# A second expert layer gathered and combined by one-hot products, its pairs of 32 slots mixed among those of 64

**Trace summary.** How to read it: one execution, slowest core, us unless ns; L and a number is a source line. 1 busy time by engine, 2 the same in 40 slices (tenths; PEclk the granted TensorE clock), 3 DMA queues, 4 the chain that set the end, 5 groups by cost and what they waited for, 6 DMA issues and landing times. The chain is left out here.

```text
span 3185.8 us, 44029 instructions
## 1 busy us (share of the span) xinstructions
PE 2647.9 (83%) x17438; PEld 1840.2 (58%) x17438; DVE 1182.5 (37%) x1846; ACT 844.7 (27%) x1250; POOL 244.1 (8%) x214
## 2 busy tenths in 40 slices
PE   5787599999997599598764557999889989989798
PEld 4666443344342486343222226988549989887698
DVE  2444632211112624411110026438645454445443
ACT  1141111111111223111100005426524344334442
POOL 0000200221003110100110020000100000000000
PEclk7898699999998799699887778999999999999899
DMA  8824699999987334699999975533325344341551
GB/s 326 318 91 180 273 392 426 398 364 411 423 362 318 147 99 179 245 385 422 407 425 415 425 294 225 198 110 134 132 93 225 145 186 196 119 167 55 198 198 73
DMA packets 124505, 810.85 MB, mean 255 GB/s; under 512 B 31784, under 2 KB 33448, under 8 KB 71976
## 3 DMA queue, kind: packets, MB, share of 16 engines
q1 hardware_dynamic: 90648, 718.88, 56.3%
q0 software_dynamic: 19168, 53.65, 4.4%
q10 hardware_dynamic: 14512, 35.89, 2.9%
HBM read 762.12 MB, written 56.84 MB: 257 GB/s over the span
## 5 line engine op out<-in xcount | busy, mean ns | idle before, releaser
L2391 PE MATMUL psum<-second_x_hi,ffn_up_hi 128*128 128x256 f32 x1408 | 402.2, 286 | 22.1 <-DVE ffn_up_lo L2500 22.1
L2391 PE MATMUL psum<-second_x_lo,ffn_up_hi 128*128 128x256 f32 x1408 | 401.6, 285 | 0.0
L2391 PE MATMUL psum<-second_x_hi,ffn_up_lo 128*128 128x256 f32 x1408 | 401.4, 285 | 0.0
L1585 PE MATMUL psum<-experts_ahead_ring_up,moe_cols 128*64 128x512 f32 x1568 | 360.6, 614 | 34.5 <-issue 34.4
L1949 DVE TENSOR_TENSOR experts_gated<-experts_silu,psum 128x256 f32<-128x256 f32 (+1 forms) x93 | 34.1, 366 | 693.5 <-ACT experts_silu L1735 693.5
L2391 PEld LDWEIGHTS psum<-second_x_hi,ffn_up_hi 128*128 128x128 f32 x1408 | 273.6, 194 | 25.0 <-DVE ffn_up_lo L2500 23.6
L1592 PE MATMUL psum<-experts_ahead_ring_up,moe_cols 128*32 128x256 f32 x2432 | 178.0, 444 | 117.1 <-issue 116.6
L2391 PEld LDWEIGHTS psum<-second_x_lo,ffn_up_hi 128*128 128x128 f32 x1408 | 273.6, 194 | 1.4
L2391 PEld LDWEIGHTS psum<-second_x_hi,ffn_up_lo 128*128 128x128 f32 x1408 | 273.5, 194 | 0.0
L1585 PEld LDWEIGHTS psum<-experts_ahead_ring_up,moe_cols 128*64 128x64 f32 x1568 | 115.1, 141 | 245.8 <-issue 245.0
L2468 DVE TENSOR_TENSOR ffn_up_lo<-second_ring_up,ffn_up_hi 128x4096 fp32r<-128x4096 f32 x40 | 177.0, 4426 | 110.3 <-ACT ffn_up_hi L2428 110.3
(11 more groups left out here) (518 smaller groups left out, 4413.9 us busy)
## 6 DMA issues: line engine op xcount, KB each, us to landing
experts_ahead_ring_up<-in_experts SPq DMA_DIRECT2D x130, 2048.0 KB
experts_ahead_ring_down<-in_experts SPq DMA_DIRECT2D x130, 1024.0 KB
second_ring_up<-in_ffn SPq DMA_DIRECT2D x44, 2048.0 KB, 9.2
second_ring_down<-in_ffn SPq DMA_DIRECT2D x44, 1024.0 KB
results<-experts_y ACTq DMA_DIRECT2D x49, 512.0 KB
second_ring_up<-in_attn_w_qkv SPq DMA_DIRECT2D x9, 2048.0 KB
results<-ab_zeros SPq DMA_DIRECT2D x32, 512.0 KB
ab_ahead_ab_in_w<-in_w_mod SPq DMA_DIRECT2D x6, 2048.0 KB
```

The lines of the kernel that those rows point to most:

```text
L1585: last = nc.tensor.matmul(psum[64 * e:64 * e + 64, bank, :], x[:, k, 64 * e:64 * e + 64], w[:, k, :, :].rearrange("p a n -> p (a n)"), sta ...
L2391: last = nc.tensor.matmul(psum[:, 2 * m + kind, 0:LAT], w[:, j, k, at], h[:, k, :], start=k == 0 and which == 0, stop=k == KD - 1 and whic ...
```

**Old kernel.**

| what | value |
|---|---|
| median of three runs | 3181.65 us (3179.26 to 3190.05) |
| the profiled execution, own time | 3187.65 us |
| its span in the profile | 3185.8 us |
| TensorE busy (matmul) in the span | 2647.9 us, 83% |
| VectorE, ScalarE, GpSimd busy | 1182.5, 844.7, 244.1 us |
| mean granted TensorE clock | 0.909 |
| read from and written to memory | 762.12 and 56.84 MB |
| expert weights, both layers | 130 loads of 2048 KB and 130 of 1024 KB |

**Reference program.**

```python
def moe_ffn(h, w_router, e_bias, w_gate, w_up, w_down, s_gate, s_up, s_down):
    scores = jax.nn.sigmoid((h @ w_router).astype(jnp.float32))
    _, idx = lax.top_k(scores + e_bias.astype(jnp.float32), TOP_K)
    wts = jnp.take_along_axis(scores, idx, axis=-1)
    wts = wts / wts.sum(-1, keepdims=True) * ROUTE_SCALE
    ...
        a = jax.nn.silu(xb @ w_gate[e]) * (xb @ w_up[e])
        return a @ w_down[e]
    ...
    routed = jnp.zeros((n_tok + 1, d), h.dtype).at[slot_tok].add(y)[:n_tok]
    shared = (jax.nn.silu(h @ s_gate) * (h @ s_up)) @ s_down
    return routed + shared
# and around it, in the layer
    x = layer_norm(DN_ALPHA * x + g2 * ff_lat, ln2_g[l], ln2_b[l])
```

**Modification.** In the second layer tokens no longer pass through memory. VectorE builds for each job a one-hot matrix of tokens by slots (hot) by comparing the slot numbers with the place of each token. TensorE multiplies the token rows, split into a high and a low part in fp32r, by that matrix and gets the gathered columns, for two units at a time (turn). The share of each slot is a product with the same matrix, and it is applied in the gate. The matrix, transposed, carries the results of a job back to the tokens: combine adds them in four PSUM banks that stay open from the shared expert's down product to the last job. The residual and the norm stand at the end of the same stage. The routing is computed anew for this, without lists of tokens. Both shared tiles come first; then pairs 0 to 3 with 64 slots, the two times 32 further slots of pairs 2 and 3, five pairs of 64, seven times one pair of 64 and two of 32, and two pairs of 32. The first weight loads are issued in the stage that computes the token rows. The first layer is unchanged. The core of the diff:

```diff
--- before.py
+++ after.py
+class ResidentPlan:
...
+        pieces_of = [pieces for n, pieces in CLASSES[1] for _ in range(n)]
+        caps = [sum(pieces) for pieces in pieces_of for _ in range(2)]
+        self.caps = np.array(caps)
+        wide = [("full", p, 0) for p in range(N_EXPERTS // 2) if pieces_of[p] == (64,)]
+        both = [("full", p, 0) for p in range(N_EXPERTS // 2) if pieces_of[p] == (64, 32)]
+        slim = [("third", p, 0) for p in range(N_EXPERTS // 2) if pieces_of[p] == (32,)]
+        assert len(wide) + len(both) + len(slim) == N_EXPERTS // 2 and len(both) % 2 == 0
+        first = [job for job in wide if job[1] < KEPT // 2]
+        rest = wide[len(first):]
+        alone = len(rest) - (len(slim) // 2 - 1)
+        mixed = [job for n, job in enumerate(rest[alone:]) for job in (job, *slim[2 * n:2 * n + 2])]
+        routed = first + both + [("third", p, 64) for _, p, _ in both] + rest[0:alone] + mixed + slim[-2:]
+        self.routed = routed
+        pairs = list(dict.fromkeys(p for _, p, _ in routed))
+        self.items = [SHARED] + [2 * p + e for p in pairs for e in range(2)]
...
+        self.jobs = [("shared", (0,)) for _ in range(self.tiles)] + [(kind, (item_of[2 * p], item_of[2 * p + 1])) for kind, p, _ in routed]
...
+        self.group_of = [u // 2 for u in self.unit_of]
...
+def resident_experts_stage(nc, name, psum, ident, ring, cols, inputs, h_hi, h_lo, acc, x, vector_rows):
...
+    turn_at = {}
+    for g, first in enumerate(group_first):
+        if g >= 1:
+            turn_at[first - 2], turn_at[first - 1] = (g, 0), (g, 1)
...
+            sp.wait_ge(order_known, 1)
+            for _, kind, item in loads:
+                if kind == "up":
+                    if item >= ring.up_depth:
+                        sp.wait_ge(ups, plan.last_use[item - ring.up_depth] + 1)
+                    ring.load_up(sp, item, place(item))
+                else:
+                    sp.wait_ge(downs, plan.last_use[item - ring.down_depth] + 1)
+                    ring.load_down(sp, item, place(item))
+            sp.wait_ge(ups, plan.last_use[vec_item] + 1)
+            for v in (2, 0, 1):
+                sp.dma_start(vec[:, v, :], rows_of(vector_rows[v])).then_inc(vec_loaded, 16)
...
+        def gather_operands(i, t):
+            kind = routed[i][0]
+            if kind == "full":
+                return hot[:, slot_of[i], t, :]
+            return hot[:, slot_of[i], t, :].rearrange("p (e h s) -> p e h s", e=2, h=2)[:, :, 0, :]
+        def gather_parts(g):
+            group = plan.groups[g]
+            kinds = {routed[i][0] for i in group}
+            span = slice(slot_of[group[0]], slot_of[group[-1]] + 1)
+            if kinds == {"full"} and len(group) == 2:
+                return [(0, 256, lambda t: hot[:, span, t, :])]
+            if kinds == {"third"}:
+                return [(0, 64 * len(group), lambda t: hot[:, span, t, :].rearrange("p j (e h s) -> p j e h s", e=2, h=2)[:, :, :, 0, :])]
+            return [(plan.column(i), P if routed[i][0] == "full" else 64, lambda t, i=i: gather_operands(i, t)) for i in group]
...
+            def shares_of_slots(slot, shares):
+                for t in range(tok_tiles):
+                    last = nc.tensor.matmul(psum[:, TURN, 0:2], hot_f32[:, slot, t, :], shares(t), start=t == 0, stop=t == tok_tiles - 1)
+                return last
...
+            def turn_hot(slot):
+                for t in range(tok_tiles):
+                    last = nc.tensor.transpose(psum[:, TURN, 256 + t * P:256 + (t + 1) * P], hot_f32[:, slot, t, :], ident[:])
+                return last
+            def turn(g, half):
+                for k in range(4 * half, 4 * half + 4):
+                    bank = psum[:, DOWN + k % 4 // 2, k % 2 * 256:k % 2 * 256 + 256]
+                    for at, width, operand in gather_parts(g):
+                        terms = [(part, t) for t in range(tok_tiles) for part in (h_hi, h_lo)]
+                        for which, (part, t) in enumerate(terms):
+                            last = nc.tensor.matmul(bank[:, at:at + width], part[:, t, k * P:(k + 1) * P], operand(t), start=which == 0, stop=which == len(terms) - 1)
+                last.then_inc(turned, 1)
+            def combine(kind, place, at=0, closes=False):
+                for t in range(tok_tiles):
+                    for half in range(2):
+                        to = hot_t[:, place, half if kind != "full" else 0, t * P:(t + 1) * P]
+                        first = half * BANK if kind == "full" else at
+                        for part in (y_hi, y_lo):
+                            last = nc.tensor.matmul(psum[:, SUMS + 2 * t + half, :], to, part[:, first:first + BANK], start=False, stop=closes and part is y_lo)
+                return last
...
+            for i in range(n_routed + 1):
+                j = n_shared + i
+                if i < n_routed:
+                    kind = routed[i][0]
+                    wait_up(j)
+                    pe.wait_ge(turned_out, 4 * (plan.group_of[i] + 1))
+                    up_product(kind, cols[(plan.group_of[i] + 1) % 2][:, :, plan.column(i):plan.column(i) + (P if kind == "full" else 64)], jobs[j][1]).then_inc(ups, 1)
+                pe.wait_ge(prepared_out, i + 1)
+                pe.wait_ge(gates_out, min(j, n_jobs))
+                if i + 1 < n_routed:
+                    pe.wait_ge(hot_ready, i + 2)
+                    pair = routed[i + 1][1]
+                    last = shares_of_slots(slot_of[i + 1], lambda t: share[:, t, 2 * pair:2 * pair + 2])
+                if 1 <= i <= n_routed:
+                    last = turn_hot(slot_of[i - 1])
+                if i <= n_routed:
+                    last.then_inc(prepared, 1)
+                if i == owners_at + 1:
+                    pe.wait_ge(rest_known, 1)
+                if i >= 2:
+                    pe.wait_ge(y_his, i - 1)
+                    pe.wait_ge(y_los, i - 1)
+                if i in turn_at:
+                    g, half = turn_at[i]
+                    pe.wait_ge(hot_ready, plan.groups[g][-1] + 1)
+                    pe.wait_ge(turned_out, 4 * g + 2 * half)
+                    turn(g, half)
+                if i >= 2:
+                    combine(routed[i - 2][0], i % 2).then_inc(combined, 1)
+                if 1 <= i <= n_routed:
+                    if i in turn_at:
+                        g, half = turn_at[i]
+                        pe.wait_ge(turned_out, 4 * g + 2 * half + 2)
+                    down_of(j - 1)
+                if i == owners_at:
+                    pe.wait_ge(owners_ready, 1)
+                    nc.tensor.matmul(psum[:, DOWN + 1, 0:n], every, greater, start=True, stop=True).then_inc(owners, 1)
+                if i < n_routed:
+                    pe.wait_ge(gates, j + 1)
+                    pe.wait_ge(prepared_out, i + 2)
+                    turn_gates(routed[i][0]).then_inc(gates_turned, 1)
...
+            def build(i):
+                kind, pair, done = routed[i]
+                if plan.freed_by[i] is not None:
+                    dve.wait_ge(prepared, plan.freed_by[i] + 3)
+                size = size_of(kind)
+                of = placed[:, :, 2 * pair:2 * pair + 2]
+                numbered = inputs.slots[:, done:done + size]
+                for t in range(tok_tiles):
+                    if kind == "full":
+                        wide = [P, 2, size]
+                        to = hot[:, slot_of[i], t, :].rearrange("p (e s) -> p e s", s=size)
+                        last = v.tensor_tensor(to, numbered.unsqueeze(1).to_broadcast(wide), of[:, t, :].unsqueeze(2).to_broadcast(wide), ALU.is_equal)
+                    else:
+                        wide = [P, 2, 2, size]
+                        to = hot[:, slot_of[i], t, :].rearrange("p (e h s) -> p e h s", h=2, s=size)
+                        last = v.tensor_tensor(to, numbered.unsqueeze(1).unsqueeze(1).to_broadcast(wide), of[:, t, :].unsqueeze(2).unsqueeze(3).to_broadcast(wide), ALU.is_equal)
+                last.then_inc(hot_ready, 1)
...
+    def second_experts():
+        with Stage(nc, "moe1") as st:
+            cols = [a[:, 2:4, :].rearrange("p t d -> p (t d)").rearrange("p (k n) -> p k n", n=LAT) for a in (acc, x)]
+            inputs = ResidentInputs(nc, st, i["w_router"][1], i["moe_bias"][1], i)
+            ring = ExpertRing(nc, st, i["experts"], N_EXPERTS + 1, RESIDENT)
+            h_hi, h_lo = (st.sbuf(k, [P, 2, D], F32R) for k in ("h_hi", "h_lo"))
+            def columns_loads(sp):
+                inputs.loads(sp)
+                for kind, item in (("up", 0), ("down", 0), ("up", 1), ("up", 2), ("down", 1), ("down", 2), ("up", 3), ("up", 4), ("down", 3)):
+                    place = ring.first + (N_EXPERTS if item == 0 else RESIDENT.items[item])
+                    (ring.load_up if kind == "up" else ring.load_down)(sp, item, place)
+            resident_rows_stage(nc, "h2_1", psum, ident, x, acc, scale_shift1, h_hi, h_lo, cols[0], columns_loads)
```

(148 more changed lines are left out.)

465 lines of the change are left out of this document (added).

**After the run.** Faster: a run takes 1.2% less time than it did.

The changed kernel took 3142.5 us (median; 3139.3 to 3154.1) against 3183.4 us for the kernel before beside it (3179.3 to 3190.1). The ratio is 0.9876 with a 95% interval of 0.9845 to 0.9907: 41 us faster at the medians, against 45 us forecast, and inside the forecast range. The profiled execution took 3140.8 us, its span is 3139.0 us.

What follows compares the result with a forecast made beforehand. DMA bound the old layer; TensorE would set the first ten jobs, then loads. Shared tiles to 1356 us, jobs to 1514, loads 339 to 1853, end 27: second block near 1880, not 1925, gaining 45; 3,136 us, range 3,105 to 3,168.

Steps and rivals of the forecast that it cites:

- The DMA engines bound the layer before: Second expert layer, first block, before the change: DMA share 1.01 at 421 GB/s, TensorE working 36 of 50 us.
- the first ten routed jobs are set by TensorE: Changed layer's first ten routed jobs: TensorE takes 16 us per 64-slot pair against 15 us loading; the ring limits loading ahead.
- the third and fourth pair hold their ring places until their further 32 slots are done: Early routed jobs: these two pairs keep their weights until their 32s are done, which stops the loads; no separate size given.
- Routing and both shared tiles end 59 us after the layer begins: Start of the changed layer: routing and both shared tiles were expected to end near 1356 us.
- Ten jobs take 158 us: First ten routed jobs: 16 us per 64-slot pair, about 11 per 32, some 8 for narrower gathers, ending near 1514 us.
- The loads left then take 339 us: After the first ten routed jobs: the 143 MB of loads left take 339 us, to 1853 us.
- Three pairs of the mixed order need 40 us of TensorE against 45 us of loading: Mixed part of the layer: each three pairs need some 40 us of TensorE against 45 us of loading.
- The end takes 27 us: End of the layer: last down product, split, combination and norm add about 27 us; second block starts near 1880 us.
- The strongest doubt: Mixed part: full weight loads and engine waits make TensorE need 55 us per three pairs, ending near 3,210 us; slower 0.09.

**Why the forecast held, and where it was off.**

The forecast was 45 us faster, and the kernel became 41 us faster (ratio 0.9876). The main cause is the way out of the layer. From the last down product to the second block it took 56.3 us before and takes 25.9 us now, because the results of all experts are summed in PSUM by then and nothing has to be stored, gathered and added. These 30.4 us are most of the 35.2 us that the layer lost between the two traces. In a run of the kernel before with two gathered rows for each token instead of eight, the way fell by 14.0 us and the time by 11.7 us, so it lies on the path. Most of the rest is the 15.2 us from the last down product to the first use of gathered rows; that is read from the trace and was not taken away by itself.

The steps, one by one:

- *The DMA engines bound the layer before.* Right in the main: share 0.98 to 1.01 from the first routed job on. In the first 105 us TensorE had no gap either.
- *The bytes saved buy little, because the first ten routed jobs are set by TensorE and the ring of weight buffers lets the loads run no further ahead.* Right, and the larger part of the story. Up to its last down product the layer moves 22 MB less, 52 us at 425 GB/s, yet gets there only 4.8 us sooner, and its first load is issued 10.8 us sooner. The DMA share is 0.49 over the first six routed jobs, where the loads wait for TensorE to free places. With 17.8 MB of stores put back into the changed kernel it was 25 us slower, and only the mixed part (pairs of 64 and of 32 in turn), where the share is full, grew (344.2 us instead of 323.3). That the third and fourth pair hold their ring places until their further 32 slots are done was part of the argument; no run took it away alone.
- *Routing and both shared tiles end 59 us after the layer begins.* Right: 54.7 us.
- *Ten jobs take 158 us: 16 us a pair of 64, 11 us a pair of 32, 8 us for narrow gathers.* 153.3 us in all. A pair of 64 with a wide gather costs 15.5 us, a pair of 32 about 10.2. Three of the ten have a narrow gather (products of 64 and 128 columns in place of 256) and last 22.2, 20.6 and 20.6 us, so narrow gathers cost some 17 us here and not 8, and 7 us more in the eleventh job, which lasts 22.2 us. Shorter jobs made up for it, above all the first, second and seventh, at 9.8, 14.9 and 13.8 us: the sum was right by errors that cancelled.
- *The loads left then take 339 us.* This step was mis-sized: 359.5 us pass to the last down product. The bytes were nearly right, 359.5 us at 402 GB/s being 145 MB against 143 forecast; the rate was not the 421 GB/s that a window of the layer before had shown. In the eleventh job, which a narrow gather stretches, it was 284 GB/s over 22.2 us, which alone is 7.2 us lost; the mixed part ran at 414 and the rest at 393 GB/s, 4.5 us lost in each.
- *Three pairs of the mixed order need 40 us of TensorE against 45 us of loading.* Loading takes 44.4 us, but TensorE needs 44.3 and waits nowhere, so nothing is left to catch up with. The 4 us more go with the narrow gather: 0.11 us a product at 64 and at 128 columns alike, and a combination at 0.43 us a product behind it, at half clock. With the low half of every gather left out the kernel took 3108.8 us, 32 us under the changed kernel, and the period stayed at 44.4 us with TensorE now waiting. So in the changed kernel both TensorE and the loads are at their limit in that part, and the loads allow it no shorter period; the gathers cost their time mostly in the jobs before it, where 26 of the 32 us were won.
- *The end takes 27 us.* Right: 25.9 us.

Added up, the layer is 10 us longer than forecast (4.7, 4.7 and 1.1 us won, 20.5 us lost in the loads): it gave 35.2 us and not 45. That the medians lie 41 us apart is nearer to the forecast than its steps were, and that much is luck; the two traces are single executions, no run shows where the other 6 us come from, and the interval of the ratio reaches about 10 us to either side.

The strongest doubt had been that narrow gathers would cost a full weight load and make TensorE set the mixed part at 55 us a period. The first half of it came true, at 0.11 us a product; the period came to 44.3 us. The Trainium skill ("TensorE: Matmul & The Clock Gate", LDWEIGHTS) gives the time of a weight load by its columns alone; an estimate from its formula is 107 ns for 128 columns. The trace agrees at the full clock, with 0.11 us between products that each load 128 columns and stream 64 or 128.

Mixing pairs of 64 and 32, the last part of the change, is worth nothing that was measured: with all pairs of 64 first the kernel took 3139.2 us, ratio 0.9873 (0.9857 to 0.9890). A pair of 64 needs 15.5 us of TensorE and 14.8 us of loading, so there is almost nothing to even out, and the mixed groups bring the narrow gathers.

**What to carry to other kernels.**

Taking traffic out of a stage that is bound by DMA pays only as far as the loads can use the room: look at the DMA share in the jobs where the compute engine has no gap, and at how far the ring lets loads run ahead. Here 22 MB less brought the last down product only 4.8 us forward. A serial stage behind the bound one (store, gather, add) was the surer gain: 14.0 us taken from it came out as 11.7 us of time. Before balancing two kinds of jobs by order, compare each kind's compute time with its own loading time; here the larger kind's compute was 5% over its loading, and order moved nothing.

**What the hardware showed that was not expected.**

TensorE's granted clock fell from 1.00 to 0.50 (2.4 to 1.2 GHz) while it issued products without a gap in the profile: it fell in the course of fp32r products of 64 and 128 columns, each with its own weight load, and rose again in the 512-wide products behind them. Gathers of 256 columns did not do this: in a job with a wide gather the clock stood at 1.00 from 1443.3 to 1458.8 us, and in the kernel without mixing in the same window and in that of 1552 to 1567 us, with TensorE busy throughout. The Trainium skill ("TensorE: Matmul & The Clock Gate", The HAM clock gate) gives the lower level as the default and that of an idle engine. In these traces an engine that the profile shows busy throughout had it too. In the four jobs of 64 slots among the first eleven that have one, a narrow gather with the slow combination behind it cost 5 to 7 us a job more than a wide one.
